# Neighbourhood attention on VectorE: second head's reciprocal between the next pair's bias addition and maximum, copy of the oldest output first

**Profile.** The page is one execution under the profiler, slowest core; times in us unless marked ns, Lnnn a source line. Parts: engine busy times, 40 slices in busy tenths (PEclk is TensorE's granted clock), DMA queues, the critical chain, the costliest instruction groups (busy, mean ns, idle before and its releaser), DMA issues.

```text
span 1862.5 us, 23603 instructions
## 1 busy us (share of the span) xinstructions
PE 1749.2 (94%) x9693; PEld 1045.8 (56%) x9694; DVE 979.6 (53%) x1680; ACT 462.8 (25%) x790; POOL 412.6 (22%) x233
## 2 busy tenths in 40 slices
PE   5999998989999999989988999999999999987987
PEld 2777556878788888888655443333433334322332
DVE  4864766656635434550272765454565544755413
ACT  4333356642222222252262100100010000100111
POOL 1432562442343444443550000000000000000000
PEclk8999998999999999999999999999999999989998
DMA  9345100234555542247218899999999999999995
GB/s 369 124 177 199 52 1 2 92 136 137 203 181 181 182 189 104 90 109 184 69 36 337 371 426 426 389 403 402 427 387 426 426 426 417 410 425 426 425 426 239
DMA packets 105734, 485.67 MB, mean 261 GB/s; under 512 B 26512, under 2 KB 53569, under 8 KB 77949
## 3 DMA queue, kind: packets, MB, share of 16 engines
q1 hardware_dynamic: 105144, 483.02, 65.8%
q10 hardware_dynamic: 453, 0.65, 0.1%
HBM read 482.57 MB, written 1.07 MB: 260 GB/s over the span
## 4 chain that ended last, share of the span: by engine, by line
PE 65%; DMA 8%; DVE 5%; issue 1%; POOL 1%; ACT 1%; SPq 0%; DVEq 0%; POOLq 0%; ACTq 0%
PE PS L2854 17%; PE PS L2892 11%; DMA BIG<-in_od_exp_wu 8%; PE PS L2656 5%; PE PS L2657 5%; PE PS L2660 5%; PE PS L2876 4%; PE PS L2242 3%; PE PS L2244 3%; PE PS L2243 3%; PE PS L2828 2%; PE PS L2774 1%; PE PS L2818 1%; POOL BIG L824 1%; DVE RT L1607 1%
## 5 line engine op out<-in xcount | busy, mean ns | idle before, releaser
L2854 PE MATMUL PS<-BIG,QB 128*64 128x448 f32 x1152 | 228.4, 551 | 19.4 <-DMA BIG<-in_od_exp_wu 14.8
L773 POOL TENSOR_TENSOR BIG_parts<-BIG,QB_parts 128x2048 fp32r<-128x2048 f32 x33 | 156.0, 4728 | 227.1 <-ACT QB_parts L941 226.9
L2892 PE MATMUL PS<-BIG,ZS 128*64 128x512 f32 x840 | 185.0, 593 | 2.5 <-ACT ZS L1354 2.5
L1348 ACT ACTIVATE QB<-PS 64x448 f32<-64x448 f32 x64 | 34.6, 541 | 590.1 <-PE PS L2854 590.1
L2854 PEld LDWEIGHTS PS<-BIG,QB 128*64 128x64 f32 x1152 | 83.3, 139 | 158.9 <-issue 157.6
L773 POOL TENSOR_TENSOR BIG_parts<-BIG,BIG_parts 128x2048 fp32r<-128x2048 f32 (+1 forms) x25 | 114.7, 4588 | 151.5 <-ACT BIG_parts L941 143.8
L2656 PE MATMUL PS<-HB_parts,QB_parts 128*128 128x512 f32 (+1 forms) x384 | 141.0, 373 | 0.4 <-issue 0.4
L2135 DVE STREAM_TRANSPOSE ZS<-CM 32x224 f32<-32x224 f32 x224 | 129.0, 576 | 3.3
L2159 DVE TENSOR_TENSOR CM<-QB,PS 32x448 f32<-32x448 f32 (+1 forms) x46 | 28.3, 615 | 192.8 <-ACT QB L1349 192.6
L2854 PE MATMUL PS<-BIG,HB 128*64 128x448 f32 x608 | 121.7, 557 | 7.8 <-DMA BIG<-in_od_exp_wu 4.6
L2892 PEld LDWEIGHTS PS<-BIG,ZS 128*64 128x64 f32 x840 | 63.8, 137 | 115.0 <-issue 111.9
(11 more groups left out here) (442 smaller groups left out, 3304.6 us busy)
## 6 DMA issues: line engine op xcount, KB each, us to landing
BIG<-in_od_exp_wg SPq DMA_DIRECT2D x55, 1792.0 KB, 18.6
BIG<-in_od_exp_wu SPq DMA_DIRECT2D x55, 1792.0 KB, 22.5
BIG<-in_od_exp_wd SPq DMA_DIRECT2D x50, 1792.0 KB, 19.7
BIG<-in_ada_w SPq DMA_DIRECT2D x24, 2048.0 KB, 8.2
QB<-in_od_exp_wg SPq DMA_DIRECT2D x9, 1792.0 KB, 15.7
XT<-in_od_exp_wu SPq DMA_DIRECT2D x9, 1792.0 KB, 19.6
QB<-in_od_exp_wd SPq DMA_DIRECT2D x7, 1792.0 KB, 10.7
XT<-in_od_exp_wd SPq DMA_DIRECT2D x7, 1792.0 KB, 14.6
```

Of the source, the lines that this page charges most:

```text
L773: pool.tensor_tensor(r12(w), w, r12(high), ALU.subtract).then_inc(split_l, 1)
L2854: last = mm(PS[64 * u:64 * u + 64, c, 0:GROUP], XGS[x][:, 4 * part + k, 0:64], wgu[u][:, k, GROUP * c:GROUP * c + GROUP], start=(part + k ...
L2892: last = mm(PS[64 * n:64 * n + 64, bank, :], HET[:, s % 2, k, r0:r0 + 64], half[:, a, :], start=(k == 0), stop=(k == 6))
```

**Starting point.**

| | us |
|---|---|
| median of 3 runs | 1865.94 (1863.74 to 1866.21) |
| span of the profiled execution | 1862.5 |
| TensorE matmul busy | 1749.2 (94%) |
| VectorE busy | 979.6 (53%) |
| ScalarE busy | 462.8 (25%) |
| GpSimd busy | 412.6 (22%) |
| neighbourhood attention, first score matmul to first matmul of the next stage | 918.31 to 983.89 |

**Task.**

```python
def row_block(r):
    ...
    s_nb = jnp.einsum('bqhd,brqwhd->bhqrw', q_r, k_win).astype(F32) * scale + bias
    s_ctx = jnp.einsum('bqhd,bkhd->bhqk', q_r, k_ctx).astype(F32) * scale
    s = jnp.concatenate([s_nb.reshape(bsz, H, GRID_W, n_nb), s_ctx], axis=-1)
    p = jax.nn.softmax(s, axis=-1).astype(v.dtype)
    p_nb = p[..., :n_nb].reshape(bsz, H, GRID_W, wr, WIN_C)
    return jnp.einsum('bhqrw,brqwhd->bqhd', p_nb, v_win) + jnp.einsum('bhqk,bkhd->bqhd', p[..., n_nb:], v_ctx)
```

**Modification.** In each round VectorE's order becomes: copy of the output of pair i - 4, the first head's reciprocal and multiplication of pair i - 1, bias addition of pair i, the second head's reciprocal of pair i - 1, maximum and negation of pair i. Where `both_heads` holds, the order stays.

```diff
+                def scores_of(i):
+                    return PS[:, 2 * (i % 2):2 * (i % 2) + 2, 0:pairs[i][2] * P]
+
+                def prepared(i):
+                    dve.wait_ge(att_s, base + i + 1)
+                    between(i, scores_of(i))
+
                 def largest(i):
-                    v = PS[:, 2 * (i % 2):2 * (i % 2) + 2, 0:pairs[i][2] * P]
                     at = 2 * (i % 4)
-                    dve.wait_ge(att_s, base + i + 1)
-                    between(i, v)
-                    seq(dve.tensor_reduce(RT[:, 8 + at:10 + at], v, AX.X, ALU.max))
+                    seq(dve.tensor_reduce(RT[:, 8 + at:10 + at], scores_of(i), AX.X, ALU.max))
                     dve.tensor_scalar(RT[:, at:at + 2], RT[:, 8 + at:10 + at], -scale, None, ALU.mult).then_inc(att_max, 1)
...
-                def normalise(i):
+                def normalise_first(i):
                     at = 2 * (i % 4)
                     dve.wait_ge(att_p, 2 * (base + i) + 1)
                     seq(dve.reciprocal(RT[:, 24 + at:25 + at], RT[:, 16 + at:17 + at]))
                     v = pm[:, 2 * (i % 3), 0:pairs[i][2] * P]
                     dve.tensor_scalar(v, v, RT[:, 24 + at:25 + at], None, ALU.mult).then_inc(att_pn, 1)
+
+                def second_root(i):
+                    at = 2 * (i % 4)
                     dve.wait_ge(att_p, 2 * (base + i) + 2)
                     dve.reciprocal(RT[:, 25 + at:26 + at], RT[:, 17 + at:18 + at]).then_inc(att_r, 1)
...
                 for i in range(len(pairs) + 4):
                     if i - 4 >= 0:
                         take_out(i - 4)
+                    follows = 0 <= i - 1 < len(pairs)
+                    if follows and not both_heads:
+                        normalise_first(i - 1)
+                    if i < len(pairs):
+                        prepared(i)
+                    if follows and not both_heads:
+                        second_root(i - 1)
                     if i < len(pairs):
                         largest(i)
-                    if 0 <= i - 1 < len(pairs):
-                        normalise_both(i - 1) if both_heads else normalise(i - 1)
+                    if follows and both_heads:
+                        normalise_both(i - 1)
```

**Outcome.** The edit hardly moved the run time (+0.38%).

| | before | after |
|---|---|---|
| median, us | 1865.94 (1863.74 to 1866.86) | 1872.39 (1870.84 to 1873.72) |
| ratio to before | | 1.0038, 95% interval 1.0028 to 1.0048 |
| span of the profiled execution, us | 1862.5 | 1870.6 |
| neighbourhood attention, first score matmul to first matmul of the next stage, us | 65.58 (918.31 to 983.89) | 72.99 (919.33 to 992.32) |
| first to fifth bias addition, us | 13.72 | 17.02 |

The change made the kernel 0.38% slower. The stage itself grew by 7.41 us in the trace: 3.30 at its start, 3.99 over the next eleven pairs, 0.12 at its end. The medians moved by 6.45, so the stage accounts for the slowdown to within 1 us.

A forecast was written before the change was run, and what follows sets the result against it. The prediction took a new loop within one pair, over ScalarE's exponential, to set the stage's pace: +0.8 us over 12 pairs, +1.3 at the start, some 0.4 back at the end, +1.7 in all, so 1867.5 us, range 1865.2 to 1870.0.

The forecast's parts named there:

- TensorE's wait for GpSimd goes: Neighbourhood stage: second-head transposes, waiting 14 times for GpSimd's multiplication, stop waiting as the second reciprocal moves up nearly two microseconds.
- A new loop closes: Neighbourhood stage, within one pair: 3.73 us instead of 3.66 us each, so 12 pairs at +0.07 us add +0.8 us.
- the sum: The new loop's 3.73 us: bias addition to exponential 2.19, to reciprocal 0.81, to multiplication 0.20, multiplication 0.49, moved reciprocal 0.04.
- The strongest way to a slowdown: First head's multiplication beside GpSimd, 0.67 us instead of 0.49: 15 times 0.18 us added, time 1870.3 us.
- The start loses its head start: Start of the neighbourhood stage: fourth bias addition three periods after 919.68, at 930.87 instead of 929.60, +1.3 us.
- Some 0.4 us back at the end: End of the neighbourhood stage: GpSimd's last multiplication no longer queues behind the one before, an estimated 0.4 us back.

**Why the prediction was wrong.**

The prediction was 1867.5 us, no clear change, in a range of 1865.2 to 1870.0; the kernel took 1872.39 us, against 1865.94 before.

- **TensorE's wait for GpSimd goes: right.** Its transposes waited 14 times and 5.7 us for GpSimd's multiplication before the change; after it no matmul does, and one weight load does, for 0.5 us.
- **A new loop closes, from bias addition over the exponential to the first head's multiplication and the next bias addition, at 3.73 us: the loop is right, and its size held only without interference.** With GpSimd's multiplication halved, a pair took 3.66 us wherever the negation was not held, and with the negation in two instructions 3.70 us; in the changed kernel it is 4.01 us. Two small errors of the sum partly cancel, which is luck: the multiplication delays the next bias addition by 0.40 us, not 0.49, and the moved reciprocal the maximum by 0.07 us, not 0.04.
- **The step that failed: the sum took the stretch from bias addition to exponential from the old order, 2.19 us, with a negation of 0.17 us in it.** In the changed kernel that stretch took 2.61 us (945.75 to 948.36), where the sum had 2.23 with the reciprocal. The held negation is the main cause of the slowdown. The moved reciprocal lets GpSimd start its multiplication 1.05 us ahead of the negation, and the negation, two numbers a row, then ends when GpSimd ends: 0.52 us or more in 14 of 16 pairs. Over the eleven pairs from the fifth on, that loop makes 3.99 us of the stage's 7.41. Three runs show it. With the reciprocal put back behind the negation, and everything else as changed, the negation took 0.17 us and the kernel 1864.9 us, against 1865.1 before. With the negation written as two instructions of one number each it was not held, the stage was 3.78 us shorter than in the changed kernel, and the kernel took 1868.2 us, against 1865.4 before. With GpSimd's multiplication halved, the negation took 0.17 us where GpSimd was done in time, and 1.12 us where its next instruction followed.
- **GpSimd as the danger was seen, but on the wrong instruction.** The strongest way to a slowdown was put on the first head's multiplication, 0.67 in place of 0.49 us. In the changed kernel that one keeps its 0.49 us.
- **The start loses its head start: the fourth bias addition comes 1.3 us later, and the pairs behind it keep the period. The first half is near, the second failed.** The fourth came 11.30 us after the first, against 9.92 before, +1.38; 0.38 of that is a held negation, so the nearness is in part luck. The fifth came 5.72 us behind that, against 3.80 before and 3.73 in the sum; counted from the first, it was 3.30 us late. What the sum left out is that TensorE then stands idle for 2.7 us until ScalarE's first copies, and goes on at the 1.2 GHz level, a granted clock of 0.50 over the next 5.7 us. The first pair's multiplication with the values and the fifth scores took 3.92 us there (933.68 to 937.60), and 2.09 us at a granted clock of 1.00 before the change (931.20 to 933.29): 1.83 of the 3.30 us. With the old order kept for the first four pairs the start lost nothing, and the kernel took 1868.5 us. With the first head's part alone moved up it lost 0.86 us, with both parts moved and the negation not held 2.09.
- **Some 0.4 us back at the end, where GpSimd's last multiplication no longer queues: not there.** The end is 0.12 us longer, as the last negation is held too; with the negation in two halves it is 0.19 us shorter.

The trace of the kernel before had the warning. In its earlier attention GpSimd works at the same time, and its timeline shows the same negation (1608 there) held behind an addition on GpSimd:

```profile
254.96 0.60 POOL L806 TENSOR_TENSOR HB<-HB,BIG 128x210 f32<-128x210 f32 x1
255.09 0.49 DVE L1608 TENSOR_SCALAR RT<-RT 128x2 f32<-128x2 f32 x1
```

It ends at 255.58, GpSimd's addition at 255.56. The median of that line was 170 ns and its longest 587 ns; the prediction took the short one without asking what made the long one.

The Trainium skill's page "SBUF — State Buffer", section "Who interferes with whom", says that VectorE and GpSimd share a pair of ports to the on-chip memory, that an operation of VectorE on a tensor and a scalar can contend with GpSimd for them when it runs in a mode that uses both of VectorE's ports, and that an instruction with at most one input from that memory, outside these modes, does not. The traces agree: the two-element negation was held for 0.36 us (0.53 against 0.17), the one-element negations in the same place were not (0.21 us for both). The Trainium skill's page "VectorE: DVE Perf Modes", section "Mode 2×_2P", gives as the condition that operands lie in that memory and that their outermost dimension other than one is even, or odd and the same for source and destination. Two numbers a row meet that, and one number a row has no such dimension, which fits; which mode an instruction ran in is not in the traces.

That the hold is half of it, and the start most of the rest, is shown. Why moving the reciprocal as well makes the start 1.2 us worse than moving the first head's part alone, with nothing held (2.09 against 0.86 us), no run isolates. The traces show where most of it lies: the same matmuls, the first pair's values and the fifth scores, took 2.95 us with both parts moved and the negation in two halves (932.50 to 935.45, the granted clock 0.50 until 934.30), and 2.09 us with the first head's part alone (932.69 to 934.78, at 1.00). There TensorE's long wait, for GpSimd, came earlier (1.82 us, to 928.37), and so did the stretch at 0.50 behind it (928.37 to 931.43). That the place of the wait decides where the clock is low is argued from this order in time.

**What to carry to other kernels.**

When a move lets GpSimd start earlier, list which VectorE instructions it will newly run beside, look in the trace for the same kind held beside GpSimd, and add a hold for each of these in the loop that sets the pace, however small the instruction is: here the negation went from 0.17 to 0.52 us, while the maximum beside the same multiplication kept its 1.20 us. An instruction whose longest duration in the trace is three times its median, as here 587 and 170 ns, can be telling of such a neighbour; look up the neighbour before using the median. A tiny scalar operation can be written with one element a row to escape the hold, at a cost of 0.04 us here (0.21 against 0.17).

**What was not expected of the hardware.**

The hold seems to depend on how far GpSimd's multiplication has come. In the changed kernel's second pair, the negation beside it is not held, 0.95 us after GpSimd's recorded start; from 1.05 us on, in the fourteen pairs behind it, it always is:

```profile
925.40 1.60 POOL L824 TENSOR_SCALAR BIG<-BIG,RT 128x512 f32<-128x512 f32 x1 [7.09 <-DVE RT L1633]
...
926.35 0.17 DVE L1612 TENSOR_SCALAR RT<-RT 128x2 f32<-128x2 f32 x1
```

It also goes the other way. In the kernel with the first head's reciprocal and multiplication moved alone, VectorE's multiplication begins 0.89 us after GpSimd's recorded start; there VectorE's keeps 0.49 us and GpSimd's takes 1.83 us in place of 1.56. The Trainium skill's page "SBUF — State Buffer", section "Who interferes with whom", says that whichever issues first keeps the ports for its whole instruction. The recorded starts here don't agree with that: GpSimd's span begins first, and VectorE still passes 0.89 and 0.95 us into it. The profile gives GpSimd's spans only roughly, so whether the ports were already taken at the recorded start stays open. GpSimd's addition of the window mask, which follows on GpSimd without a pause, held VectorE's multiplication 0.11 us after its start (1.44 us in place of 0.49), with the second head's reciprocal moved alone.
